# Block 0 of a two-model kernel: x first, a new loop plan, three input products split, taps in the loop

### What is the reference?

```python
def first_block(x, c, ctx, c_ctx, ada_w, ada_b, ...):
    rope = axial_rope_tables(x.shape[1])
    h, hc = x, ctx
    for i in range(DEPTH):
        m = ada_mod(c, ada_w[i], ada_b[i])[:, None]          # silu(c) @ w + b, six vectors of 1024
        hn = modulate(rms_norm(h, norm1_g[i]), m[:, :, 0], m[:, :, 1])
        ...
        if is_even:
            kv_ctx = context_kv(hcn, ev_w_in[e], ev_k_g[e])
            lat_out, _ = even_mixer(hn, *prm, rope, kv_ctx)
            h = h + m[:, :, 2] * lat_out
        ...
        h = h + m[:, :, 5] * ec_moe(modulate(rms_norm(h, norm2_g[i]), m[:, :, 3], m[:, :, 4]), *moe)

def even_mixer(hm, w_in, q_g, k_g, conv_w, conv_b, ln_g, ln_b, w_out, rope, kv_prefix):
    proj = hm @ w_in                                         # q 512, k and v 256, u 512, gate 512 columns
    q = rms_norm(...); k, v = split_kv(...); q, k = rope(q), rope(k)
    k, v = concatenate(kv_prefix, (k, v))
    attn = block_attention(q, k, v)                          # 8 query heads, 2 key heads, 256 + 256 keys
    g = u * jax.nn.sigmoid(gate)
    g = depthwise_conv(g, conv_w) + conv_b                   # 31 taps, 512 channels
    g = jax.nn.silu(layer_norm(g, ln_g, ln_b))
    return jnp.concatenate([attn, g], axis=-1) @ w_out
```

### What does the change do?

- The stream brings `ada0b` ahead of `ev_kv`, and TensorE uses it in that order: all of `ada0b` after q, and `ada0c` after the keys and values, both ahead of the attention loop. The loop holds 12 modulation chunks in place of 16, by a table (`LOOP_ADA`).
- The rows of x are normed and transposed ahead of the third modulation chunk and of the small parameters' columns.
- The second half of u and both halves of gate are computed as three products of high and low parts of x and of the weights. ScalarE makes the high parts, VectorE the low ones. The parts use memory in which the convolution's padded input and its sums are put later, so the gate's product begins when the first half of gate is done.
- The taps ahead of the loop are 40, 18, 14 and 8 (before: 40, 30 and 14); the first four pairs of the loop take 10, 12, 11 and 11 (before: 9 and 6 in turn).
- Both copies of the transposed probabilities are ScalarE's (before: one each on VectorE and ScalarE). The layer norm's mean is taken one pair earlier, and some of the splits of the output weights are made later.

```diff
@@ -71,7 +71,7 @@
-STREAM = [("ada0a", 4), ("ev_u", 1), ("ev_gate", 1), ("ev_q", 1), ("ev_kv", 1), ("ada0b", 4),
+STREAM = [("ada0a", 4), ("ev_u", 1), ("ev_gate", 1), ("ev_q", 1), ("ada0b", 4), ("ev_kv", 1),
           ("ada0c", 4), ("ada1a", 4), ("ada1b", 4), ("ada1c", 4), ("ev_out", 2), ("moe0", 24), ("wk", 1),
@@ -209,7 +209,7 @@
         cw = at(9848, c=CT, j=34)
-        cwrow = at(5632, d=512)
+        cwrow = gate_bc[:, 512:1024]
         grow = at(9336, i=P)
@@ -296,6 +296,8 @@
+        in_hi = parts_of("scratch", KD * N, 3584).rearrange("p (k n) -> p k n", k=KD)
+        inw_hi = [parts_of("scratch", SLOT // 2, first) for first in (5632, 7680)]
         evw_hi = [rows_hi.rearrange("p k n -> p (k n)"), parts_of("scratch", SLOT // 2, 5632)]
@@ -388,7 +390,7 @@
-        SPLIT_INPUTS = ["ev_out", "mix1", "y", "mix2", "w_out", "xattn", "wo", "mlp"]
+        SPLIT_INPUTS = ["x", "ev_out", "mix1", "y", "mix2", "w_out", "xattn", "wo", "mlp"]
         NORM_BANKS = {n: (4, 5, 6, 7) for n in TRANSPOSED}
@@ -419,8 +421,12 @@
         PAIRS = NT * NQ // 2
-        TAPS_FIRST, TAPS_Q, TAPS_KV, TAPS_LOOP = 40, 30, 14, (4, 3, 2)
-        MEAN_AT, VAR_AT, ROOT_AT = 5, 6, 7
+        IN_HALVES = [("ev_u", 1), ("ev_gate", 0), ("ev_gate", 1)]
+        LOOP_ADA = [[(3, 0), (3, 1)], [(3, 2), (3, 3)], [(4, 0)], [(4, 1), (4, 2)], [(4, 3)], [(5, 0), (5, 1)], [(5, 2)], [(5, 3)]]
+        LOOP_COLUMNS = {1: 3, 4: 4, 7: 5}
+        LOOP_TAPS = [(3, 3, 4), (4, 3, 5), (4, 3, 4), (4, 3, 4)] + [(0, 0, 0)] * 4
+        TAPS_FIRST, TAPS_Q, TAPS_CTX, TAPS_KV = 40, 18, 14, 8
+        MEAN_AT, VAR_AT, ROOT_AT = 4, 6, 7
         EV_HALVES = [(0, 1), (1, 1), (0, 0), (1, 0)]
@@ -455,6 +461,13 @@
                 yield n, w, lo, hi
+        def in_half(n):
+            name, half = IN_HALVES[n]
+            w, lo = (v.rearrange("p (k n) -> p k n", k=KD)[:, :, 256 * half:256 * half + 256]
+                     for v in (ring[:, slot_of(FIRST[name]), :], ring_r[slot_of(FIRST[name])]))
+            return w, lo, inw_hi[n % 2].rearrange("p (k n) -> p k n", k=KD)
@@ -549,8 +562,9 @@
             sp.dma_start(ctx_rows, a["ctx"][0].rearrange("(t p) d -> p t d", p=P)).then_inc(sem("ctx_in"), 16)
+            modulations(1)
             columns("ev_kv", evw, 1, width=256, col0=512)
-            for g in range(1, len(ADA)):
+            for g in range(2, len(ADA)):
                 modulations(g)
@@ -665,17 +679,37 @@
+            def in_high(n):
+                w, lo, hi = in_half(n)
+                arrived(act, FIRST[IN_HALVES[n][0]])
+                if n == 1:
+                    act.wait_ge(sem("params_ps"), 2)
+                elif n == 2:
+                    whole(act, "ev_u")
+                nc.scalar.activation(hi, w, ACT.Copy).then_inc(sem("in_high"), 1)
             act.wait_ge(sem("x_in"), 16)
...
             transposed("x", xT)
+            act.wait_ge(sem("xT_ready"), COLUMNS_READY["x"])
+            for c in range(0, KD, 2):
+                nc.scalar.activation(in_hi[:, c:c + 2, :], xT[:, c:c + 2, :], ACT.Copy).then_inc(sem("x_high"), 1)
             act.dma_start(cwrow[0:CONVK, :], a["ev_conv_w"][0]).then_inc(sem("params_in"), 16)
...
             act.dma_start(cst[:, C_FOX:], a["cst"][:, C_FOX:]).then_inc(sem("params_in"), 16)
+            for n in range(3):
+                in_high(n)
+            act.wait_ge(sem("cleared"), 3)
+            nc.scalar.activation(sm[:, 208:209], ones[:, 0:1], ACT.Sigmoid)
             act.wait_ge(sem("ctx_in"), 16)
-            squares("ctx", ctx_rows, by_token(flat(cT)))
+            for t in range(NT):
+                if t:
+                    act.wait_ge(sem("norm_ss"), 2 * NORMS.index("ctx") + t)
+                row_squares("ctx", ctx_rows, ps[:, 0:2, :].rearrange("p b f -> p (b f)"), t, None, 0)
             for l in range(2):
@@ -694,7 +728,7 @@
             transposed("ctx", cT)
-            for w, bank in ((0, 2), (1, 3)):
+            for w, bank in ((0, 2), (1, 0)):
                 if w:
@@ -742,10 +776,11 @@
             for q in range(PAIRS):
-                act.wait_ge(sem("ev_pT_ps"), 2 * q + 2)
                 if q:
                     act.wait_ge(sem("ev_pv"), q)
-                nc.scalar.activation(flat(pT[:, 1]), pb(5), ACT.Copy).then_inc(sem("ev_pT_act"), 1)
+                for w in range(2):
+                    act.wait_ge(sem("ev_pT_ps"), 2 * q + w + 1)
+                    nc.scalar.activation(flat(pT[:, w]), pb(4 + w), ACT.Copy).then_inc(sem("ev_pT"), 1)
                 for n in (2 * q + 2, 2 * q + 3):
@@ -754,23 +789,23 @@
                     nc.scalar.activation(flat(csq), flat(cacc), ACT.Square).then_inc(sem("cv_sq"), 1)
-                    ev_high(0, 1)
                 if q == VAR_AT:
...
                     nc.scalar.activation(lnrow[:, :], lnrow[:, :], ACT.Sqrt).then_inc(sem("roots"), 1)
-                    act.wait_ge(sem("cv_sum"), 2)
-                    ev_high(1, 1)
+                    ev_high(0, 1)
+            act.wait_ge(sem("cv_sum"), 2)
+            ev_high(1, 1)
+            attn_high(1)
             act.wait_ge(sem("cv_norm"), 1)
...
                                      bias=cw[:, c, 33:34]).then_inc(sem("cv_out"), 1)
-            attn_high(1)
-            ev_high(0, 0)
             for b in range(2):
...
                 nc.scalar.activation(ev_x[0][0][:, c, :], cacc[:, c, :], ACT.Copy).then_inc(sem("x_high"), 1)
+            ev_high(0, 0)
             ev_high(1, 0)
@@ -1315,22 +1350,32 @@
+            normed("x", h, rows)
             dve.wait_ge(sem("params_ps"), 2)
...
                 nc.vector.tensor_reduce(stack[:, l, :], ident.rearrange("p (j l e) -> p l e j", j=4, l=2)[:, l], AX.X, ALU.add)
-            normed("x", h, rows)
             ada_rows(0, 0)
...
             transposed("x", xT)
+            for b in range(4):
+                c = slice(2 * b, 2 * b + 2)
+                dve.wait_ge(sem("x_high"), b + 1)
+                nc.vector.tensor_tensor(rows_hi[:, c, :], xT[:, c, :], in_hi[:, c, :].bitcast(F32), ALU.subtract)\
+                    .then_inc(sem("x_split"), 1)
+            for n in range(3):
+                w, lo, hi = in_half(n)
+                dve.wait_ge(sem("in_high"), n + 1)
+                nc.vector.tensor_tensor(lo, w, hi.bitcast(F32), ALU.subtract).then_inc(sem("in_low"), 1)
             normed("ctx", ctx_rows, ctx_rows)
...
             edge = CONVK // 2
+            dve.wait_ge(sem("ev_part"), 2)
             link.mark(nc.vector.memset(gpad[:, :, 0:edge], 0.0))
@@ -1372,6 +1417,8 @@
             transposed("ctx", cT)
+            taps(TAPS_CTX)
+            ada_rows(1, 3)
             taps(TAPS_KV)
@@ -1415,10 +1462,11 @@
-            ada_rows(1, 3)
+            mod_cols(1, 3)
+            ada_rows(2, 7)
             dve.wait_ge(sem("ev_qkT_ps"), 2)
             nc.vector.tensor_copy(kT, pb(2)).then_inc(sem("ev_kT"), 1)
-            mod_cols(1, 3)
+            mod_cols(2, 3)
@@ -1465,40 +1513,37 @@
             for q in range(PAIRS):
-                taps(TAPS_LOOP[0])
+                taps(LOOP_TAPS[q][0])
                 weighted(q)
-                if q % 2:
-                    ada_rows(2 + q // 2, 3)
-                    mod_cols(2 + q // 2, 3)
-                else:
-                    taps(TAPS_LOOP[1])
+                taps(LOOP_TAPS[q][1])
+                if q in LOOP_COLUMNS:
+                    ada_rows(LOOP_COLUMNS[q], 3)
                 if q == ROOT_AT:
                     ln_scale()
-                dve.wait_ge(sem("ev_pT_ps"), 2 * q + 1)
-                if q:
-                    dve.wait_ge(sem("ev_pv"), q)
-                nc.vector.tensor_copy(flat(pT[:, 0]), pb(4)).then_inc(sem("ev_pT_dve"), 1)
+                elif q in LOOP_COLUMNS:
+                    mod_cols(LOOP_COLUMNS[q], 3)
+                taps(LOOP_TAPS[q][2])
                 for n in (2 * q + 2, 2 * q + 3):
...
                         ev_max(n)
+                if q == MEAN_AT:
+                    ln_center()
                 if q == PAIRS // 2 + 1:
                     attn_low(0)
-                if q == MEAN_AT:
-                    ln_center()
                 if q == VAR_AT:
                     ln_inverse()
-                    ev_low(0, 1)
-                taps(TAPS_LOOP[2])
+            ev_low(0, 1)
+            attn_low(1)
             ev_low(1, 1)
-            attn_low(1)
+            mod_cols(5, 3)
             dve.wait_ge(sem("mo_shift"), 1)
             nc.vector.tensor_copy(router_bias, ps[:, 2, 0:E])
-            ev_low(0, 0)
             for b in range(2):
...
                     .then_inc(sem("x_split"), 1)
+            ev_low(0, 0)
             ev_low(1, 0)
@@ -2060,8 +2105,10 @@
             pe.wait_ge(sem("ada_b_in"), 16)
-            for q in range(3):
+            for q in range(2):
                 ada(0, q, 0)
+            transposes("x", rows)
+            ada(0, 2, 0)
             pe.wait_ge(sem("gains_in"), 8 * 16)
@@ -2069,7 +2116,6 @@
             last.then_inc(sem("params_ps"), 1)
```

(52 more changed lines are left out.)

### What did one profiled run look like?

How to read it: one execution, slowest core, us unless ns; L and a number is a source line. 1 busy time by engine, 2 the same in 40 slices (tenths; PEclk the granted TensorE clock), 3 DMA queues, 4 the chain that set the end, 5 groups by cost and what they waited for, 6 DMA issues and landing times. The chain is left out here.

```text
span 1650.8 us, 17611 instructions
## 1 busy us (share of the span) xinstructions
PE 1450.4 (88%) x7700; PEld 814.5 (49%) x7700; DVE 486.6 (29%) x746; ACT 338.8 (21%) x514; POOL 118.7 (7%) x113
## 2 busy tenths in 40 slices
PE   4999979888798899699798878878887999999999
PEld 2754732332242343299533323223224767788897
DVE  1786530100100100256501001001004854345443
ACT  1122410000000000234200000000004745554442
POOL 0000010000000000100100000000003044430000
PEclk9999889999989999999899999999999999999999
DMA  9989989999999999995599999999999843244410
GB/s 374 409 351 416 423 335 424 418 429 424 419 427 426 412 430 427 403 401 195 210 428 421 429 427 422 428 425 425 427 425 349 300 140 153 102 153 180 177 52 26
DMA packets 93586, 563.06 MB, mean 341 GB/s; under 512 B 8080, under 2 KB 9480, under 8 KB 53702
## 3 DMA queue, kind: packets, MB, share of 16 engines
q1 hardware_dynamic: 89792, 551.77, 82.0%
q0 software_dynamic: 2384, 9.42, 1.5%
q10 hardware_dynamic: 1334, 0.75, 0.2%
HBM read 558.74 MB, written 3.17 MB: 340 GB/s over the span
## 5 line engine op out<-in xcount | busy, mean ns | idle before, releaser
L2303 PE MATMUL ps<-ring,scratch 128*32 128x512 f32 x2016 | 431.3, 611 | 59.8 <-DMA ring<-in_moe_w_up 29.9
L2303 PEld LDWEIGHTS ps<-ring,scratch 128*32 128x32 f32 x2016 | 127.2, 112 | 350.7 <-issue 343.4
L2274 PE MATMUL ps<-ring,scratch 128*32 128x512 f32 x1024 | 200.9, 601 | 26.4 <-DMA ring<-in_moe_w_down 26.4
L2006 PE MATMUL ps<-ring_parts,scratch_parts 128*128 128x512 f32 x640 | 180.5, 403 | 5.0 <-DVE xT_parts L1251 1.4
L2006 PE MATMUL ps<-scratch_parts,ring_parts 128*128 128x256 f32 x704 | 146.1, 283 | 0.0
L2006 PEld LDWEIGHTS ps<-ring_parts,scratch_parts 128*128 128x128 f32 x640 | 119.6, 190 | 32.5 <-DVE xT_parts L1251 1.6
L648 ACT ACTIVATE ring_parts<-ring 128x2048 fp32r<-128x2048 f32 x56 | 106.4, 1919 | 92.7 <-PE ps L2006 86.6
L2274 PEld LDWEIGHTS ps<-ring,scratch 128*32 128x32 f32 x1024 | 49.7, 110 | 153.3 <-issue 105.6
L492 DVE TENSOR_TENSOR ring_parts<-ring,ring_parts 128x2048 fp32r<-128x2048 f32 x46 | 105.6, 2296 | 54.8 <-ACT ring_parts L648 53.7
L2006 PEld LDWEIGHTS ps<-scratch_parts,ring_parts 128*128 128x128 f32 x704 | 114.7, 189 | 0.2
L1594 DVE TENSOR_TENSOR scratch<-ps,gate_bc 128x512 f32<-128x512 f32 x16 | 11.1, 692 | 246.2 <-PE ps L2274 246.2
(11 more groups left out here) (401 smaller groups left out, 1556.1 us busy)
## 6 DMA issues: line engine op xcount, KB each, us to landing
ring<-in_moe_w_gate SPq DMA_DIRECT2D x64, 2048.0 KB, 30.3
ring<-in_moe_w_down SPq DMA_DIRECT2D x64, 2048.0 KB, 30.0
ring<-in_moe_w_up SPq DMA_DIRECT2D x62, 2048.0 KB, 19.9
ring<-in_ada_w SPq DMA_DIRECT2D x24, 2048.0 KB, 20.9
ring<-in_mlp_w SPq DMA_DIRECT2D x16, 2048.0 KB, 8.9
ring<-in_sc_w_in SPq DMA_DIRECT2D x6, 2048.0 KB, 21.0
ring<-in_w_in SPq DMA_DIRECT2D x6, 2048.0 KB, 20.9
ring<-in_xattn_wkv SPq DMA_DIRECT2D x4, 2048.0 KB, 34.0
```

The lines of the kernel that those rows point to most:

```text
L2006: last = mm(out, lhs[x], rhs[y], start=start and n == 0, stop=stop and n == 2)
L2274: last = mm(ps[32 * j:32 * j + 32, banks[half], :], src[:, k, CAP * j:CAP * (j + 1)], w[:, e, col:col + 512], start=(k == 0), stop=(k == K ...
L2303: last = mm(ps[32 * j:32 * j + 32, banks[half], :], src[:, k, CAP * j:CAP * (j + 1)], w[e][kk // 2][:, col:col + 512], start=(k == 0), sto ...
```

### What were the times without the change?

| | |
|---|---|
| time, median of 3 runs | 1650.47 us (1647.53 to 1653.08) |
| profiled execution, time and span | 1652.59 us, 1650.8 us |
| busy TensorE (PE), VectorE (DVE), ScalarE (ACT), GpSimd (POOL) | 1450.4 (88%), 486.6 (29%), 338.8 (21%), 118.7 us (7%) |
| DMA | 563.06 MB, mean 341 GB/s |
| DMA GB/s, slices 1 to 8 of 40 (41.3 us each) | 374 409 351 416 423 335 424 418 |
| DMA GB/s, slices 9 to 18 | 429 424 419 427 426 412 430 427 403 401 |
| DMA GB/s, slices 19 to 22 | 195 210 428 421 |
| mean granted TensorE clock | 0.967 of full speed |

### Did it help?

The edit saved 0.61% of the run time.

The kernel after took 1639.25 us (median of 7 runs, 1638.21 to 1645.37), the kernel before 1649.28 us beside it (7 runs, 1647.39 to 1653.08): a ratio of 0.9939, 95% interval [0.9927, 0.9951], some 10 us less. The profiled execution of after has a span of 1637.4 us against 1650.8 us.

A forecast was written before the change was run, and what follows sets the result against it. The prediction took the kernel as bound by its weight stream up to the end of the first layer's experts, outside two holes; 4 us later, 8 and 6 earlier made 10 us, so likeliest 1641 us, between 1634 and 1648.

The forecast's parts named there:

- The time falls by what the first expert starts earlier: Whole kernel: the gain equals how much sooner the first products with an expert's weights begin, up to 15 us.
- the first DMA hole: Weight stream at 88 to 96 us: a ring slot held by ev_kv costs 6 us; closing it alone gains nothing.
- both holes: Weight stream at 88 to 96 and 220 to 228 us: slow DMA costs 6 and 7.2 us, with edges 15 us.
- The loop starts 3 to 4 us later, with 8 us less work in it: Attention loop: four more ada chunks run ahead of it, delaying its start 3 to 4 us and removing 8 us of work.
- Three halves as products of parts save 3 us: TensorE in block 0: 48 products of a split half cost 6.1 us against 7.0, so three halves save 3 us.
- x first: Block 0: handling x first saves about 1 us.
- VectorE's share of the splits: Block 0: the three splits cost VectorE some 10 us, in time in which it mostly waited.
- ScalarE's wait of 5.67 us for the output weights goes away: 6 us: Inside the attention loop: ev_out lands about 6 us earlier, so ScalarE's stall of 5.67 us goes away.
- In sum 10 us: Whole kernel: 4 us later at the loop's start, 8 and 6 us earlier after it, or 10 us gained.
- The other side: Attention loop's first pairs: taps of 0.4 us each pile up, VectorE sets the pace, loop ends 3 us later: 1653 us.

### Why was the prediction right, and which of its terms were off?

The main cause: TensorE comes to the first products with an expert's weights earlier (at 210.6 and 213.2 us in two traces of the kernel after, 222.7 and 221.2 in two of the kernel before), above all because the attention loop is shorter by 8.5 us in the first pair of traces and by 9.0 in the second. Four of its sixteen modulation chunks moved ahead of it, and it starts no later for them (107.2 against 107.3 us, 108.2 against 108.5). From the first expert's start to the end eight traces of five kernels need 1425.6 to 1429.3 us, whatever was changed ahead of it. That the weight stream sets the pace there is argued, from its 401 to 430 GB/s in slices 7 to 18 of the kernel before. The time fell by 10 us, from 1649.3 to 1639.3.

- *The time falls by what the first expert starts earlier; closing the first DMA hole alone gains nothing.* Borne out as far as the runs go; none closed that hole alone. The time lost in both holes follows the first expert's start: the start less that time is 206.8 to 208.7 us in eight traces. With everything of the change but four modulation chunks put back into the attention loop, the first hole was closed (420 GB/s where the kernel before had 205), the second cost 10.1 us of DMA time against 8.7, and the kernel took 0.9968 of the time before (interval 0.9955 to 0.9981), where the whole change takes 0.9938 (the mean of 0.9939 and 0.9937 in two sets of runs). With only the later splits of the output weights, the first hole stayed open and the time fell by 4.3 us (0.9974).
- *The loop starts 3 to 4 us later, with 8 us less work in it.* The work was right: 8.5 and 9.0 us. The start was mis-sized: it did not move. In the first pair of traces the four chunks with their columns put some 8.9 us of work ahead of the loop; three halves as products of parts gave 3.8 back, x first 1.1 (the first half of u starts at 34.5 in place of 35.6 us), the waits for the head norms, which the chunks filled, 1.9, and another 1.7 was the clock: two halves took 15.7 us in that trace of the kernel before and 14.1 at full clock. The waits and the clock were not in the sum. With the four chunks back in the loop TensorE stood idle for 6.29 us ahead of it, and the following work ran at half clock. So the moved chunks are worth 0.9968 - 0.9938 of the time, or 5 us; by the first expert's start, 5.7 to 8.3 us.
- *Three halves as products of parts save 3 us.* A little low. In the kernel after they took 17.3 us, some 5.8 each, against 7.0 as fp32; with fp32 halves the first expert started 4.1 and 3.0 us later in two pairs of traces, and the kernel took 1643.9 us against 1640.3 on one chip. A product of parts took 119 ns at its pace, an fp32 product of the same shape 440 ns. The Trainium skill (FP8 and Floating Point Precision, TensorE Precision Notes) counts four passes for true fp32, and 440 / 119 = 3.7 comes near it; the split form makes three products and leaves out the one of the two low parts. VectorE's share of the splits was 9.4 us, as forecast.
- *ScalarE's wait of 5.67 us for the output weights goes away: 6 us.* The wait went, and the weights landed some 5 us earlier (at about 160.1 against 165.3 us), but the size was wrong, and so was the path: that wait was hardly TensorE's. In the kernel before TensorE was idle for 2.63 us ahead of the last columns, because VectorE's own split of 2.23 us stood ahead of the last weighting; ScalarE's part was done 1.0 us before VectorE was free for it. In the other trace of the kernel before, ScalarE's wait reached TensorE with an estimated 1.2 us (0.81 us of idle time for a copy of ScalarE's and 0.35 us by which VectorE's split began later). The later splits alone, with the weights landing as late as before, left 0.44 us of the 2.63, and the kernel 4.3 us faster. The kernel after still has 2.16 us of idle time there, again for VectorE. In some executions the granted clock fell to half behind that idle time, which cost up to 4.8 us more. That term was not in the prediction. What the earlier landing is worth alone was not tried.
- *In sum 10 us.* Right in size with terms that erred against each other, and so in part by luck. The loop's start came 3 to 4 us better than forecast and the loop 5 us worse (8.5 and 9.0 us shorter where 8 + 6 was the sum). From the loop's end to the first expert the kernel after gained 3.5 us in the first pair of traces and lost 1.3 in the second, for the most part by falls of the clock that come and go.
- *The other side: the taps pile up in the first pairs and VectorE sets the loop's pace.* It did not come about: the only waits of TensorE for VectorE in the first pairs were 1.14 and 0.87 us, and the pairs took 5.9 to 8.3 us, against 6.5 to 8.0 in the first five before.

The parts do not add: 5 + 3.6 + 4.3 us is more than the whole. A likely reason, which no run shows by itself, is that the time that the split saves is of use only if TensorE has other work while VectorE norms the heads. That the stream was reordered and that x comes first were not tried by themselves; with both, the split and the later output splits, but 16 chunks in the loop, the ratio was 0.9968, about 1 us beyond the 0.9974 of the output splits alone, and the two intervals overlap.

### What carries over to other kernels?

Where a stream of weights behind a serial stage sets the end, find the first point at which the stream takes over and measure every change by when that point is reached; in these traces the time lost to holes ahead of it moved into the next hole unless that point moved. The time in which an engine waits for another one's chain is the place for independent work of a later loop. A faster product ahead of such a wait probably pays only with that work; this was not tried by itself. Work whose result is needed only behind a loop belongs behind it, if the engine that does it owes the loop its next step. And before a wait is put into a sum, look at what the idle engine itself waited for: the longest wait in the rows (5.67 us of ScalarE) was not the one that held TensorE up.

### What did the runs show of the hardware?

- TensorE's granted clock fell to half (1.2 of 2.4 GHz) or not after the same idle time, in different executions of one kernel: after 2.16 us before the last columns it stayed full in one trace of the kernel after, and fell in the other, where transposes that took 0.75 us took 1.13. The kernel after with its three split halves as fp32 again did the same: 0.75 us in one trace, 1.12 in the other, both after 2.16 us. In the kernel before it fell after 2.63 us in one trace and not after 2.25 us in the other. The first expert's start differed by 1.5 us between the two traces of the kernel before and by 2.6 between those of the kernel after. The Trainium skill (TensorE: Matmul & The Clock Gate, Part 1: The HAM clock gate) says of a kernel's start that the chip's monitoring runs freely and that the number of cold matmuls varies from run to run; these traces show such a variation in the middle of a kernel, and cannot show whether the monitoring runs freely.
- A small transfer beside a full stream is slow: the 512 KB of a gate row, issued by GpSimd while the ring was loading, took 10.5 us from issue to landing in the kernel after, and the first expert's lists waited 2.34 us for it. The same transfer in the two traces of the kernel before took 9.0 us, with a wait of 0.94 us, and 10.6 us, with a wait of 2.47 us:

```profile
205.91 0.19 DVE L1594 COPY scratch<-ps 128x32 f32<-128x32 f32 x1 [2.34 <-DMA gate_bc<-gate_scratch]
```

```profile
217.88 0.19 DVE L1549 COPY scratch<-ps 128x32 f32<-128x32 f32 x1 [0.94 <-DMA gate_bc<-gate_scratch]
```

```profile
216.37 0.19 DVE L1549 COPY scratch<-ps 128x32 f32<-128x32 f32 x1 [2.47 <-DMA gate_bc<-gate_scratch]
```

  With the four chunks back in the loop it took 8.2 us and nothing waited for it. So the wait is not new in the kernel after; it is the next thing on the path to the first expert there.
